# First attention layer: the turning of queries and keys shared between VectorE and GpSimd

## The chip, the core and the metric

The kernel runs on one core of a Trainium2 chip. The metric is device time in microseconds (us) of one execution, as a median of runs. The engines are TensorE (PE in the profile: matrix products and transposes; PEld are its weight loads), VectorE (DVE), ScalarE (ACT), GpSimd (POOL) and SyncE (SP, which here only issues transfers). Each engine works through its own queue in order and meets the others at semaphores.

## The reference, cut to what matters

The program is several layers deep on 256 rows of width 2048; only the first mixing layer is touched. It projects the normalised rows, turns queries and keys by their positions (rotary embedding), scores keys with a small index head, keeps the best 64 of each row, and does two kinds of attention:

```python
def rope(t, pos):
    half = t.shape[-1] // 2
    inv = ROPE_THETA ** (-jnp.arange(half, dtype=F32) / half)
    ang = pos.astype(F32)[:, None] * inv[None, :]
    cos = jnp.cos(ang)[None, :, None, :]
    sin = jnp.sin(ang)[None, :, None, :]
    tf = t.astype(F32)
    t1, t2 = tf[..., :half], tf[..., half:]
    return jnp.concatenate([t1 * cos - t2 * sin, t2 * cos + t1 * sin], axis=-1).astype(t.dtype)
...
dots = jnp.einsum('bqhd,bsd->bqhs', iqb, ikf) * (IDX_DIM ** -0.5)
score = jnp.einsum('bqh,bqhs->bqs', iwb * (IDX_HEADS ** -0.5), jax.nn.relu(dots))
```

What is turned in each row: 10 queries and 1 key of 128 columns, 6 queries and 6 keys of 128 columns, and 16 queries and 1 key of 64 columns for the index.

## The kernel before, in words

All layers share one stream of weights (`Stream`, `mm` in the code). A weight matrix is cut into tiles of 512 columns, a tile into chunks of 256 rows. SP loads a chunk (`_load`), ACT rounds it to a high part (`_hi`, L149), DVE subtracts that from the chunk to make a low part (`_lo`, L156), and TensorE does 12 products with the two parts (`pe`, L238). The loading ring holds 6 chunks, the rings of high and low parts 3 each; ACT and DVE run up to 2 chunks ahead of TensorE. A layer's own work on an engine is written out by hand with calls `mm.pe(pe, n)`, `mm.act(act, n)`, `mm.dve(dve, n)` between, each of which moves the stream n chunks on at that place of that engine's queue. `Pace` spreads a number of chunks evenly over a number of places.

`even_mix` is the first mixing layer. Its rows lie as two halves of 128 (m = 0, 1) in `pr`. The order in the stage that the change touches:

- SP loads the projected rows and eight constants (the last is `ident`), then moves the weight stream on.
- DVE waits for all of these. Then, for m = 0 and m = 1, it takes three groups of heads (704, 768 and 544 columns wide). A group is four products into `t1` to `t4` (L882 to L885), a wait, a difference and a sum back into `pr` (L886, L887), and a wait. After each group `rope_pace.dve` moves the stream on: seven chunks over six places, one after each group and two after the last. After the third group come two small instructions, `iw` (L890) and `ikk` (L891), and the second of them raises `roped`.
- TensorE does the same seven chunks (`mm.pe(pe, n_rope)`), then `turner.turn(pe, jobs)`: 18 jobs of up to four transposes (L317), nine for m = 0, which wait for `roped` to be 1, then nine for m = 1, which wait for 2. ACT copies each job's result out (L328). When all are copied, the score products begin (L843), and everything after them follows in TensorE's order: scores, the choice of keys (on DVE), then the attention heads.
- ACT does its seven chunks, then the copies. GpSimd has nothing to do in `even_mix`.

In DVE's code the last lines of the half decide what TensorE waits for:

```python
                        rope_pace.dve(dve)

                    V.tensor_scalar(iw[:, m, :], ...)
                    st.tell(V.tensor_copy(ikk[:, m, :] ...), roped)
```

`st.tell` raises a semaphore behind an instruction and lets the engine wait for it; `st.link` does that with the engine's own one.

Of the kernel before, what the change touches and what calls it, by code (L numbers as in the profile page):

```python
# [13 lines left out]
ALU = mybir.AluOpType  # L14
ACT = mybir.ActivationFunctionType
AX_X = mybir.AxisListType.X
P = 128
SEQ = 256
MT = SEQ // P
# [707 lines left out]
HD = 128  # L727
N_A, N_B, N_I, DI = 10, 6, 16, 64
# [4 lines left out]
C_IQ = C_VA + HD  # L733
C_IK = C_IQ + N_I * DI
C_IW = C_IK + DI
# [6 lines left out]
def even_mix(nc, name, C, mm, needed, behind, proj, y):  # L742

    SC = float(HD) ** -0.5
    with Phase(nc, name) as ph:
# [7 lines left out]
        count = ph.sb("count", [P, MT, SEQ])  # L753
        ident = ph.sb("ident", [P, P])
        W = 2 * N_B * HD
        t1 = ph.sb("t1", [P, W // 2])
        t2 = ph.sb("t2", [P, W // 2])
        t3 = ph.sb("t3", [P, W // 2])
        t4 = ph.sb("t4", [P, W // 2])
        ikk = ph.sb("ikk", [P, MT, 2 * DI])  # L760
        qkT = ph.sb("qkT", [P, N_A + 1 + 2 * N_B, SEQ])
        iT = ph.sb("iT", [P, N_I // 2 + 1, SEQ])
# [2 lines left out]
        score = ph.sb("score", [P, MT, SEQ])  # L765
        top8 = ph.sb("top8", [P, 8])
        sel = ph.sb("sel", [P, MT, SEQ])
        x_in, const_in, roped, dots_full, dots_relu, added, chosen, own_v, stored = (ph.sem(s) for s in (
            "x_in", "const_in", "roped", "dots_full", "dots_relu", "added", "chosen", "own_v", "stored"))
        prv = proj.rearrange("(m p) n -> p m n", p=P)  # L770

        def heads(m, c0, n, w=HD):
# [3 lines left out]
        for m in range(MT):  # L776
            cols = slice(m * P, (m + 1) * P)
            srcs = heads(m, 0, N_A + 1) + heads(m, C_QB, 2 * N_B)
            for g in range(0, len(srcs), 4):
                part = srcs[g:g + 4]  # L780
                jobs.append((part, qkT[:, g:g + len(part), cols], (roped, m + 1)))
            srcs = heads(m, C_IQ, N_I // 2) + [ikk[:, m, :]]
            for g in range(0, len(srcs), 4):
                part = srcs[g:g + 4]
                jobs.append((part, iT[:, g:g + len(part), cols], (roped, m + 1)))

        units = []
        for m in range(MT):
# [17 lines left out]
        dots = [(m, h) for m in range(MT) for h in range(N_I)]  # L806
        n_all = ticks(behind)
        n_rope, n_dots, n_top = n_all * 5 // 16, n_all // 4, n_all * 3 // 16
        rope_pace = Pace(mm, n_rope, 3 * MT)
        dots_pace = Pace(mm, n_dots, len(dots))  # L810
        top_pace = Pace(mm, n_top, MT * (TOPK // 8))
        soft_pace = Pace(mm, n_all - n_rope - n_dots - n_top, len(units) + 3)

        with nc.Block() as block:
            @block.sync
            def _(sp):
                mm.wait_stored(sp, needed)
                for m in range(MT):
                    sp.dma_start(pr[:, m, :], prv[:, m, 0:EVEN_MIX]).then_inc(x_in, 16)
                for t, c in ((cos, "cos"), (sin, "sin"), (cosi, "cosi"), (sini, "sini"), (causal, "causal"),  # L820
                             (band, "band"), (count, "count")):
                    sp.dma_start(t[:, :, :], C[c].rearrange("(m p) n -> p m n", p=P)).then_inc(const_in, 16)
                sp.dma_start(ident[:, :], C["ident"]).then_inc(const_in, 16)
                mm.sp(sp, n_all)
                mm.sp_out(sp)
                sp.wait_ge(soft.o_done, len(units))
                yv = y.rearrange("(m p) n -> p m n", p=P)
                sp.dma_start(yv[:, :, 0:N_A * HD], pr[:, :, 0:N_A * HD]).then_inc(stored, 16)
                sp.dma_start(yv[:, :, N_A * HD:D], pr[:, :, C_QB:C_QB + N_B * HD]).then_inc(stored, 16)
                sp.wait_ge(stored, 32)  # L830

            @block.tensor
            def _(pe):
                mm.pe(pe, n_rope)
                pe.wait_ge(const_in, 128)
                turner.turn(pe, jobs)
                turner.all_copied(pe, len(jobs))
                for n, (m, h) in enumerate(dots):
                    ns = (m + 1) * P
                    r = slice((h % 2) * DI, (h % 2 + 1) * DI)  # L840
                    if n >= 2:
                        pe.wait_ge(dots_relu, n - 1)
                    nc.tensor.matmul(soft.lg_ps[n % 2][:, 0:ns], iT[r, h // 2, m * P:(m + 1) * P],  # L843
                                     iT[r, N_I // 2, 0:ns], start=True, stop=True).then_inc(dots_full, 1)
                    dots_pace.pe(pe)
                mm.pe(pe, n_top)
                pe.wait_ge(dots_relu, len(dots))
                pe.wait_ge(chosen, 1)
                soft.tensor(pe, soft_pace)

            @block.scalar
            def _(act):
                mm.act(act, n_rope)
                turner.copy(act, jobs)
                for n, (m, h) in enumerate(dots):
                    ns = (m + 1) * P
                    act.wait_ge(dots_full, n + 1)
                    if n >= 4:
                        act.wait_ge(added, n - 3)
                    nc.scalar.activation(relu[:, n % 4, 0:ns], soft.lg_ps[n % 2][:, 0:ns], ACT.Relu,  # L860
                                         scale=float(DI) ** -0.5).then_inc(dots_relu, 1)
                    dots_pace.act(act)
                mm.act(act, n_top)
                soft.scalar(act, soft_pace)
                mm.act_out(act)

            @block.vector
            def _(dve):
                st = Steps(dve, own_v)
                V = nc.vector  # L870
                dve.wait_ge(x_in, 16 * MT)
                dve.wait_ge(const_in, 128)
                for m in range(MT):
                    for c0, n, w, co, si in ((0, N_A + 1, HD, cos, sin), (C_QB, 2 * N_B, HD, cos, sin),
                                             (C_IQ, N_I + 1, DI, cosi, sini)):
                        hw = w // 2
                        x = pr[:, m, c0:c0 + n * w].rearrange("p (h d) -> p h d", h=n)
                        a, b = x[:, :, 0:hw], x[:, :, hw:w]
                        cb = co[:, m, :].unsqueeze(1).broadcast_to([P, n, hw])
                        sb_ = si[:, m, :].unsqueeze(1).broadcast_to([P, n, hw])  # L880
                        tv = [t[:, 0:n * hw].rearrange("p (h d) -> p h d", h=n) for t in (t1, t2, t3, t4)]
                        V.tensor_tensor(tv[0], a, cb, ALU.mult)  # L882
                        V.tensor_tensor(tv[1], b, sb_, ALU.mult)
                        V.tensor_tensor(tv[2], b, cb, ALU.mult)
                        st.link(V.tensor_tensor(tv[3], a, sb_, ALU.mult))  # L885
                        V.tensor_tensor(a, tv[0], tv[1], ALU.subtract)  # L886
                        st.link(V.tensor_tensor(b, tv[2], tv[3], ALU.add))  # L887
                        rope_pace.dve(dve)

                    V.tensor_scalar(iw[:, m, :], pr[:, m, C_IW:C_IW + N_I], float(N_I) ** -0.5, None, ALU.mult)  # L890
                    st.tell(V.tensor_copy(ikk[:, m, :].rearrange("p (a d) -> p a d", a=2),  # L891
                                          pr[:, m, C_IK:C_IK + DI].unsqueeze(1).broadcast_to([P, 2, DI])), roped)
                for n, (m, h) in enumerate(dots):
                    ns = (m + 1) * P
                    dve.wait_ge(dots_relu, n + 1)
                    if h == 0:
                        i = V.tensor_scalar(score[:, m, 0:ns], relu[:, n % 4, 0:ns], iw[:, m, 0:1], None, ALU.mult)
                    else:
                        i = V.scalar_tensor_tensor(score[:, m, 0:ns], relu[:, n % 4, 0:ns], iw[:, m, h:h + 1],
                                                   score[:, m, 0:ns], ALU.mult, ALU.add)  # L900
                    st.tell(i, added)
                    dots_pace.dve(dve)
                for m in range(MT):
                    ns = (m + 1) * P
                    s = score[:, m, 0:ns]
                    st.link(V.tensor_tensor(s, s, causal[:, m, 0:ns], ALU.add))
                    for _ in range(TOPK // 8):
                        st.link(V.max(top8[:, :], s))
                        st.link(V.match_replace(s, top8[:, :], s, TAKEN))
                        top_pace.dve(dve)  # L910
                    st.link(V.tensor_scalar(s, s, TAKEN / 2, None, ALU.is_lt))
                    st.link(V.tensor_scalar(s, s, -NEG, NEG, ALU.mult, ALU.add))
                    st.link(V.tensor_tensor(sel[:, m, 0:ns], s, causal[:, m, 0:ns], ALU.add))
                dve.sem_inc(chosen, 1)
                soft.vector(dve, soft_pace)
# [2012 lines left out]
```

## Time and profile before

| | us |
|---|---|
| median of 3 runs | 2782.49 |
| lowest, highest run | 2782.40, 2784.75 |
| the profiled execution | 2787.1 |
| its span, first to last instruction | 2785.3 |
| mean granted TensorE clock, share of full speed | 0.944 |

The profile is of one execution, so sums of durations are held against its time. Times in rows count from the start of its span. A row of the timeline gives start, duration, engine, line, operation, the tile written and the tiles read, and in brackets how long the engine had been idle and what released it. A matmul's end is modelled; a start is not.

### The profile page before, as it was taken

How to read it: one execution, taken by the hardware profiler on the slowest of the kernel's cores; microseconds unless marked ns; L12 is line 12 of the kernel's file. 1: busy time of each engine (PE TensorE's matmuls, PEld its weight loads, DVE VectorE, ACT ScalarE, POOL GpSimd, SP SyncE). 2: the span in 40 equal slices, each digit the busy share in tenths (PEclk: the TensorE clock that was granted, in tenths of full speed). 3: DMA queues.
4: the chain of work that ended last, by engine and by line, in shares of the span. 5: the costliest groups of instructions: out<-in, count | busy, mean ns of one | idle time of the engine just before them, and what ended most of it. 6: DMA issues, size and time to landing. Idle time of an engine off the chain costs nothing. (4 is left out here: it accounts for less than half of the span.)

```text
span 2785.3 us, 31171 instructions
## 1 busy us (share of the span) xinstructions
PE 2439.2 (88%) x12188; PEld 2014.2 (72%) x12188; DVE 1617.1 (58%) x2295; ACT 1080.9 (39%) x1470; POOL 96.2 (3%) x161
## 2 busy tenths in 40 slices
PE   6989577899999587998999989897999899879997
PEld 5777355788888477776878777785678788767875
DVE  4588666554443254546877585545954544546764
ACT  4433144444443554452232463223543222225443
POOL 0100000100000001000000100001010000010100
PEclk9999799999999899998999999998999999989998
DMA  6667531865566236666554643238684232257763
GB/s 212 203 221 250 200 104 42 307 207 204 204 221 221 103 98 220 229 206 234 167 174 136 216 136 114 91 93 298 217 292 136 78 116 87 73 197 242 254 188 117
DMA packets 225938, 494.82 MB, mean 178 GB/s; under 512 B 16064, under 2 KB 34592, under 8 KB 220672
## 3 DMA queue, kind: packets, MB, share of 16 engines
q1 hardware_dynamic: 206592, 398.54, 42.6%
q0 software_dynamic: 19200, 94.28, 9.3%
q8 instruction: 97, 1.59, 0.2%
q14 instruction: 49, 0.40, 0.0%
HBM read 429.27 MB, written 63.51 MB: 177 GB/s over the span
## 5 line engine op out<-in xcount | busy, mean ns | idle before, releaser
L156 DVE TENSOR_TENSOR mm_lo<-mm_raw,mm_hi 128x1024 fp32r<-128x1024 f32 (+4 forms) x664 | 791.4, 1198 | 580.0 <-ACT mm_hi L149 572.7
L149 ACT CAST mm_hi<-mm_raw 128x1024 fp32r<-128x1024 f32 (+4 forms) x664 | 680.5, 1028 | 1000.9 <-PE mm_acc L238 928.7
L238 PE MATMUL mm_acc<-mm_hi,mm_aT_hi 128*128 128x512 f32 (+4 forms) x2176 | 892.5, 410 | 140.6 <-DVE mm_lo L156 91.7
L238 PE MATMUL mm_acc<-mm_lo,mm_aT_hi 128*128 128x512 f32 (+4 forms) x2176 | 861.1, 396 | 0.0
L238 PE MATMUL mm_acc<-mm_hi,mm_aT_lo 128*128 128x512 f32 (+4 forms) x2176 | 860.1, 395 | 0.0
L238 PEld LDWEIGHTS mm_acc<-mm_hi,mm_aT_hi 128*128 128x128 f32 x2176 | 427.3, 196 | 247.3 <-issue 68.4
L238 PEld LDWEIGHTS mm_acc<-mm_hi,mm_aT_lo 128*128 128x128 f32 x2176 | 425.2, 195 | 85.4
L238 PEld LDWEIGHTS mm_acc<-mm_lo,mm_aT_hi 128*128 128x128 f32 x2176 | 427.7, 197 | 74.6 <-issue 1.0
L200 ACT ACTIVATE mm_stage<-mm_acc,mm_row_scale 128x512 f32<-128x512 f32 (+4 forms) x128 | 79.5, 674 | 103.0 <-PE mm_acc L238 103.0
L238 PE MATMUL mm_acc<-mm_hi,in_yT_hi 128*128 128x512 f32 x256 | 102.8, 402 | 3.6 <-DVE mm_lo L156 3.6
L238 PE MATMUL mm_acc<-mm_lo,in_yT_hi 128*128 128x512 f32 x256 | 101.9, 398 | 0.0
L238 PE MATMUL mm_acc<-mm_hi,in_yT_lo 128*128 128x512 f32 x256 | 101.2, 395 | 0.0
L238 PE MATMUL mm_acc<-mm_hi,tail_bT_hi 128*128 128x512 f32 x224 | 90.5, 404 | 1.9 <-DVE mm_lo L156 1.9
L238 PE MATMUL mm_acc<-mm_hi,tail_bT_lo 128*128 128x512 f32 x224 | 90.0, 402 | 0.0
L238 PE MATMUL mm_acc<-mm_lo,tail_bT_hi 128*128 128x512 f32 x224 | 89.9, 401 | 0.0
L1233 ACT COPY rwk_MTt<-rwk_bank 128x512 f32<-128x512 f32 x48 | 26.7, 587 | 136.5 <-PE rwk_bank L1208 135.1
L2487 PEld LDWEIGHTS s_y<-s_CT,s_q 128*128 128x128 f32 x512 | 62.0, 192 | 3.0 <-issue 0.3
L238 PEld LDWEIGHTS mm_acc<-mm_hi,in_yT_hi 128*128 128x128 f32 x256 | 48.5, 190 | 15.8 <-DVE mm_lo L156 4.5
L2487 PE MATMUL s_y<-s_CT,s_q 128*128 128x32 f32 x512 | 59.8, 271 | 0.0
L238 PEld LDWEIGHTS mm_acc<-mm_hi,in_yT_lo 128*128 128x128 f32 x256 | 48.4, 189 | 11.5
L238 PEld LDWEIGHTS mm_acc<-mm_lo,in_yT_hi 128*128 128x128 f32 x256 | 48.6, 190 | 10.8
L1217 DVE TENSOR_TENSOR rwk_inv_x<-rwk_bank,rwk_joins 128x256 f32<-128x256 f32 x48 | 20.1, 423 | 60.7 <-PE rwk_bank L1190 60.6
(581 smaller groups left out, 2469.8 us busy)
## 6 DMA issues: line engine op xcount, KB each, us to landing
mm_raw<-in_w_in SPq DMA_DIRECT2D x456, 512.0 KB, 5.2
mm_raw<-in_w_out SPq DMA_DIRECT2D x96, 512.0 KB, 5.2
proj<-mm_stage SPq DMA_DIRECT2D x57, 512.0 KB, 3.1
mm_raw<-in_w_branch SPq DMA_DIRECT2D x48, 512.0 KB, 5.3
mm_raw<-in_w_in SPq DMA_DIRECT2D x32, 416.0 KB, 4.7
home_tab<-s5t_tab POOLq DMA_DIRECT2D x4, 2048.0 KB, 7.7
s_tab<-home_tab POOLq DMA_DIRECT2D x8, 1024.0 KB, 5.6
odd_pr<-proj SPq DMA_DIRECT2D x2, 3076.0 KB, 14.8
```

What stands on the lines that cost most here:

```text
L149: self.nc.scalar.copy(self.hi[:, c % RING, :, 0:t.w], self.raw[:, c % RAW, :, 0:t.w]).then_inc(self.hi_done, 1)
L156: self.nc.vector.tensor_tensor(self.lo[:, c % RING, :, 0:t.w], self.raw[:, c % RAW, :, 0:t.w], self.hi[:, c % RING, :, 0:t.w].bitcast(F32) ...
L200: last = self.nc.scalar.activation(self.stage[:, s, m, 0:t.w], self.acc[s][m][:, 0:t.w], ACT.Copy, scale=self.row_scale[:, t.scale, m:m + 1])
L238: last = nc.tensor.matmul(self.acc[s][m][:, 0:t.w], t.aT[a][:, k, m * P:(m + 1) * P], b[:, c % RING, k - k0, 0:t.w], start=(k == 0 and fir ...
L1217: V.tensor_tensor(self.x[:, i, :].rearrange("p (h s) -> p h s", h=QUAD), self.xb[i][:, 0:QUAD * HW].rearrange("p (h s) -> p h s", h=QUAD), ...
L1233: self.nc.scalar.copy(mT[i], self.tb[i]).then_inc(self.t_done, 1)
L2487: last = T.matmul(o, q[:, j % 2, part, m * P:(m + 1) * P], CT[:, c, j // 4, w], start=(k == 0), stop=(k == 3))
```

## The change

- `t1` to `t4` get a part of their own for each half of the rows.
- The body of DVE's loop becomes a function `rope(V, st, m, done, pass_point)`, the same six instructions for each group and the same two small ones.
- DVE calls it for m = 0 only. GpSimd, which waits for the same transfers, calls it for m = 1, with a semaphore of its own (`own_p`) for its waits and with `roped1` to say that it is done.
- The nine jobs of m = 1 on TensorE wait for `roped1` to be 1 in place of `roped` to be 2.
- `rope_pace` spreads the seven chunks over three places: two, two and three after DVE's three groups. GpSimd moves no chunks.

```diff
-        t1 = ph.sb("t1", [P, W // 2])
+        t1 = ph.sb("t1", [P, MT, W // 2])
...
-                jobs.append((part, qkT[:, g:g + len(part), cols], (roped, m + 1)))
+                jobs.append((part, qkT[:, g:g + len(part), cols], ((roped, roped1)[m], 1)))
...
-        rope_pace = Pace(mm, n_rope, 3 * MT)
+        rope_pace = Pace(mm, n_rope, 3)
...
+        def rope(V, st, m, done, pass_point):
+
+            for c0, n, w, co, si in ((0, N_A + 1, HD, cos, sin), (C_QB, 2 * N_B, HD, cos, sin),
+                                     (C_IQ, N_I + 1, DI, cosi, sini)):
...
+                tv = [t[:, m, 0:n * hw].rearrange("p (h d) -> p h d", h=n) for t in (t1, t2, t3, t4)]
+                V.tensor_tensor(tv[0], a, cb, ALU.mult)
+                V.tensor_tensor(tv[1], b, sb_, ALU.mult)
+                V.tensor_tensor(tv[2], b, cb, ALU.mult)
+                st.link(V.tensor_tensor(tv[3], a, sb_, ALU.mult))
+                V.tensor_tensor(a, tv[0], tv[1], ALU.subtract)
+                st.link(V.tensor_tensor(b, tv[2], tv[3], ALU.add))
+                pass_point()
+
+            V.tensor_scalar(iw[:, m, :], pr[:, m, C_IW:C_IW + N_I], float(N_I) ** -0.5, None, ALU.mult)
+            st.tell(V.tensor_copy(ikk[:, m, :].rearrange("p (a d) -> p a d", a=2),
+                                  pr[:, m, C_IK:C_IK + DI].unsqueeze(1).broadcast_to([P, 2, DI])), done)
+
         with nc.Block() as block:
+            @block.gpsimd
+            def _(pool):
+                pool.wait_ge(x_in, 16 * MT)
+                pool.wait_ge(const_in, 128)
+                rope(nc.gpsimd, Steps(pool, own_p), 1, roped1, lambda: None)
+
...
-                for m in range(MT):
...
+                rope(V, st, 0, roped, lambda: rope_pace.dve(dve))
```

## Rows read from the trace of the kernel before

**Rows 1.** The page's first part: busy us, share of the span, instructions.

```profile
PE 2439.2 (88%) x12188; PEld 2014.2 (72%) x12188; DVE 1617.1 (58%) x2295; ACT 1080.9 (39%) x1470; POOL 96.2 (3%) x161
```

**Rows 2.** Timeline of DVE, just before and in the stage.

```profile
284.87 3.50 DVE L156 TENSOR_TENSOR mm_lo<-mm_raw,mm_hi 128x1024 fp32r<-128x1024 f32 x3
...
312.65 0.89 DVE L882 TENSOR_TENSOR even_t<-even_pr,even_cos 128x704 f32<-128x704 f32 x1 [24.28 <-DMA even_ident<-in_const_ident]
313.46 0.88 DVE L883 TENSOR_TENSOR even_t<-even_pr,even_sin 128x704 f32<-128x704 f32 x1
...
317.71 1.23 DVE L156 TENSOR_TENSOR mm_lo<-mm_raw,mm_hi 128x1024 fp32r<-128x1024 f32 x1
318.85 0.95 DVE L882 TENSOR_TENSOR even_t<-even_pr,even_cos 128x768 f32<-128x768 f32 x1
...
324.30 1.22 DVE L156 TENSOR_TENSOR mm_lo<-mm_raw,mm_hi 128x1024 fp32r<-128x1024 f32 x1
325.44 0.72 DVE L882 TENSOR_TENSOR even_t<-even_pr,even_cosi 128x544 f32<-128x544 f32 x1
...
329.49 1.22 DVE L156 TENSOR_TENSOR mm_lo<-mm_raw,mm_hi 128x1024 fp32r<-128x1024 f32 x1
...
330.96 0.89 DVE L882 TENSOR_TENSOR even_t<-even_pr,even_cos 128x704 f32<-128x704 f32 x1
...
350.17 0.22 DVE L891 COPY even_ikk<-even_pr 128x128 f32<-128x128 f32 x1
```

**Rows 3.** Timeline of TensorE in the stage: first matmuls of chunks, then transposes and score products.

```profile
318.99 0.79 PE L238 MATMUL mm_acc<-mm_hi,mm_aT_hi 128*128 128x512 f32 x1 [17.05 <-DVE mm_lo L156]
...
325.58 0.76 PE L238 MATMUL mm_acc<-mm_hi,mm_aT_hi 128*128 128x512 f32 x1 [2.08 <-DVE mm_lo L156]
...
329.80 0.40 PE L238 MATMUL mm_acc<-mm_hi,mm_aT_lo 128*128 128x512 f32 x1
330.77 0.50 PE L238 MATMUL mm_acc<-mm_hi,mm_aT_hi 128*128 128x512 f32 x1 [0.58 <-DVE mm_lo L156]
...
337.30 0.79 PE L238 MATMUL mm_acc<-mm_hi,mm_aT_hi 128*128 128x512 f32 x1 [3.53 <-DVE mm_lo L156]
...
343.89 0.50 PE L238 MATMUL mm_acc<-mm_hi,mm_aT_hi 128*128 128x512 f32 x1 [1.11 <-DVE mm_lo L156]
...
346.77 1.03 PE L317 MATMUL even_turn<-even_ident,even_pr 128*128 128x128 f32 x8
...
352.80 1.06 PE L317 MATMUL even_turn<-even_ident,even_pr 128*128 128x128 f32 x8 [0.19 <-ACT even_iT L328]
...
359.03 0.49 PE L843 MATMUL even_lg_ps<-even_iT 64*128 64x128 f32 x4 [0.35 <-ACT even_iT L328]
```

**Rows 4.** Who waited for whom from 312 to 360: total us, times, longest.

```profile
PE mm_acc L238 <- DVE mm_lo L156: 24.3, 5, 17.0
```

**Rows 5.** Busy us (instructions) of each engine, granted clock, DMA share, GB/s, in the stage.

```profile
312.65:359.03 46.38, 29.56 (x124) 21.67 (x124) 37.29 (x47) 13.08 (x22) 0.00 (x0) 0.79 0.26 80
```

**Rows 6.** Timeline of POOL: its longest instruction, and those around the stage.

```profile
105.86 1.69 POOL L2257 DMA_DIRECT2D s5t_bre<-in_s_b_re  x1
...
285.20 0.53 POOL L2266 DMA_DIRECT2D home_tab<-s5t_tab  x1 [31.48 <-DVEq L2392]
492.33 0.72 POOL L532 DMA_DIRECT2D in_at<-y  x1 [206.60 <-POOLq L54]
```

**Rows 7.** Groups of DVE by line and shape: count, busy us, mean ns, idle before.

```profile
L906 DVE TENSOR_TENSOR even_score<-even_score,even_causal 128x256 f32<-128x256 f32 x1 | 0.4, 424 | 0.0
L906 DVE TENSOR_TENSOR even_score<-even_score,even_causal 128x128 f32<-128x128 f32 x1 | 0.3, 285 | 0.0
L911 DVE TENSOR_SCALAR even_score<-even_score 128x256 f32<-128x256 f32 x1 | 0.3, 284 | 0.0
L911 DVE TENSOR_SCALAR even_score<-even_score 128x128 f32<-128x128 f32 x1 | 0.2, 219 | 0.0
```

More of the change, by code:

```diff
@@ L755, in even_mix @@
         W = 2 * N_B * HD
-        t1 = ph.sb("t1", [P, W // 2])
-        t2 = ph.sb("t2", [P, W // 2])
-        t3 = ph.sb("t3", [P, W // 2])
-        t4 = ph.sb("t4", [P, W // 2])
+        t1 = ph.sb("t1", [P, MT, W // 2])
+        t2 = ph.sb("t2", [P, MT, W // 2])
+        t3 = ph.sb("t3", [P, MT, W // 2])
+        t4 = ph.sb("t4", [P, MT, W // 2])
         ikk = ph.sb("ikk", [P, MT, 2 * DI])
@@ L767, in even_mix @@
         sel = ph.sb("sel", [P, MT, SEQ])
-        x_in, const_in, roped, dots_full, dots_relu, added, chosen, own_v, stored = (ph.sem(s) for s in (
-            "x_in", "const_in", "roped", "dots_full", "dots_relu", "added", "chosen", "own_v", "stored"))
+        x_in, const_in, roped, dots_full, dots_relu, added, chosen, own_v, own_p, roped1, stored = (ph.sem(s) for s in (
+            "x_in", "const_in", "roped", "dots_full", "dots_relu", "added", "chosen", "own_v", "own_p", "roped1", "stored"))
         prv = proj.rearrange("(m p) n -> p m n", p=P)
@@ L784, in even_mix @@
                 part = srcs[g:g + 4]
-                jobs.append((part, iT[:, g:g + len(part), cols], (roped, m + 1)))
+                jobs.append((part, iT[:, g:g + len(part), cols], ((roped, roped1)[m], 1)))
         units = []
@@ L812, in even_mix @@
         soft_pace = Pace(mm, n_all - n_rope - n_dots - n_top, len(units) + 3)
-        with nc.Block() as block:
+        def rope(V, st, m, done, pass_point):
+            for c0, n, w, co, si in ((0, N_A + 1, HD, cos, sin), (C_QB, 2 * N_B, HD, cos, sin),
+                                     (C_IQ, N_I + 1, DI, cosi, sini)):
+                hw = w // 2
+                x = pr[:, m, c0:c0 + n * w].rearrange("p (h d) -> p h d", h=n)
+                a, b = x[:, :, 0:hw], x[:, :, hw:w]
+                cb = co[:, m, :].unsqueeze(1).broadcast_to([P, n, hw])
+                sb_ = si[:, m, :].unsqueeze(1).broadcast_to([P, n, hw])
+                tv = [t[:, m, 0:n * hw].rearrange("p (h d) -> p h d", h=n) for t in (t1, t2, t3, t4)]
[9 more added lines that the diff above has]
+                                  pr[:, m, C_IK:C_IK + DI].unsqueeze(1).broadcast_to([P, 2, DI])), done)
+        with nc.Block() as block:
+            @block.gpsimd
[3 more added lines that the diff above has]
+                rope(nc.gpsimd, Steps(pool, own_p), 1, roped1, lambda: None)
             @block.sync
@@ L872, in _ @@
                 dve.wait_ge(const_in, 128)
-                for m in range(MT):
[L874 to L892, printed above, removed]
+                rope(V, st, 0, roped, lambda: rope_pace.dve(dve))
                 for n, (m, h) in enumerate(dots):
```

## The prediction

> **What bounds the kernel now.** I read the busy table first: TensorE 88% of the span, GpSimd (POOL) 3% [rows 1]. For the whole program TensorE is the engine to relieve, and POOL has room. But the change touches one stage of about 46 us, so I went to the timeline of that stage, engine by engine.
>
> VectorE (DVE) starts to turn at 312.65, when the last constant has landed, and runs almost without a gap until 350.2 [rows 2]. Each group of six instructions is followed by a subtraction at L156 that prepares one weight chunk for TensorE. From start to start, group and all its waits included, the 704-wide group takes 317.71 - 312.65 = 5.06 us, the 768-wide 324.30 - 318.85 = 5.45, the 544-wide 329.49 - 325.44 = 4.05, together 14.56 for one half of the rows; a subtraction takes 318.85 - 317.71 = 1.14.
>
> TensorE has seven weight chunks to do here. Two of them are done before DVE starts; the third to seventh start at 318.99, 325.58, 330.77, 337.30 and 343.89, each just after its subtraction, then the transposes follow without a gap: first half at 346.77, second at 352.80, first score product at 359.03 [rows 3]. TensorE waits 24.3 us in all for L156, 17.0 of it before the third chunk [rows 4]. So DVE sets this stage: seven chunks are late because their subtractions stand behind the turning. TensorE does not wait for the second half's turned rows: they are ready at 350.4, it comes to them at 352.80. The granted clock over the stage is 0.79 [rows 5], between its levels of 1.2 and 2.4 GHz (0.5 and 1.0): after each idle stretch TensorE starts at the lower. A late microsecond here is late for good: the transposes, the score products and the choice of keys follow in one order on TensorE.
>
> **The change, part by part.**
>
> *Removed from DVE:* 18 turning instructions, 14.56 us, and two small ones (between the last subtraction of the first half and the second half's start: 330.96 - 329.49 - 1.14 = 0.33). Left in DVE's stage: 18 turning instructions (14.56), seven subtractions before it (now 2, 2 and 3 behind the three groups: 7 x 1.14 = 8.0), two small ones: 22.9 us, against 37.7 now (312.65 to 350.4). The same seven subtractions are made in both kernels.
>
> *Added to POOL:* the 18 instructions and the two small ones. No row shows POOL doing arithmetic on a wide tile. Bound below: DVE's own 14.56 + 0.33 = 14.9; to be quicker POOL would have to read faster than any row on DVE shows [rows 7]. Bound above: nothing on POOL in the trace is longer than 1.69 us for one instruction (a transfer's issue, L2257) [rows 6]; with that on top of DVE's time each, 14.9 + 20 x 1.69 = 48.7. I take 0.72 on top, what POOL needs for an instruction over a whole 128-row tile (L532) [rows 6], because that has the shape of what is added: 1.56 us (704), 1.63 (768), 1.395 (544), in sum 27.5, and 1.8 for the small two: 29.3. As an estimate from the Trainium skill (GPSIMD Engine Reference, 3.1), 4.497 us for 2048 columns, the 18 would take 26.6; no run here shows it.
>
> *Waits and queues.* POOL issued its last transfer at 285.20 and its next comes at 492.33 [rows 6], so nothing stands behind the 20 instructions on POOL, and no transfer is moved. SP's queue is untouched. TensorE's waits for the second half now go to POOL; behind them stand all nine transposes of that half and the score products. The four larger buffers cost no time.
>
> *Do the two engines run side by side?* This decides the sign. The rows on DVE's own reading: a two-input instruction needs 424 - 285 = 139 ns for 128 more columns, a one-input one 284 - 219 = 65 [rows 7]. So DVE reads about two columns in a step whether from one or two inputs, and a two-input instruction is at that ceiling for its whole length. All 18 turning instructions and all subtractions are of this form. POOL's 18 read two inputs of the same rows too. Either POOL has paths of its own or it takes time from DVE; the first is not seen anywhere, the second fits a ceiling. The issue of a transfer on POOL at 285.20 took its usual 0.53 inside a 3.50 us stretch of L156 [rows 2, 6], which speaks for side by side, but that instruction reads no tile. I therefore forecast that they take turns, instruction by instruction.
> By the Trainium skill (SBUF — State Buffer, Who interferes with whom) a DVE instruction with two inputs in SBUF and a GpSimd instruction that reads SBUF block each other for a whole instruction. By that rule the sum is the one that follows; without it the stage would come out as in the first rival. No row here shows the two together.
>
> *Sum with turns.* Each DVE instruction is followed by one of POOL's:
> 6 of 704: 5.06 + 6 x 1.56 = 14.4, to 327.1. Two subtractions with two 768-wide: 2.3 + 3.3 = 5.6, to 332.6. Four of 768 with four of 768: 3.6 + 6.5 = 10.2, to 342.8. Two of 768 with two of 544: 1.8 + 2.8 = 4.6, to 347.4. Two subtractions with two of 544: 2.3 + 2.8 = 5.1, to 352.5. Two of 544 with two of 544: 1.35 + 2.8 = 4.1, to 356.6. POOL's eighteen are then through, its small ones by 358.4. DVE has four of 544 left (2.7, to 359.3), then the seventh chunk's subtraction (1.14, to 360.5).
> TensorE: chunks five and six get their subtractions near 350 and 352.5 and are done by 358; the seventh starts at 360.6 after some 2.7 us idle and takes 4.5, as the chunk that began at 325.58 after 2.08 idle did (to 330.1) [rows 3]. The transposes begin at 365.1 instead of 346.77: 18.3 later. Their own 12.3 us (346.77 to 359.03) are unchanged, POOL's half is ready long before, and DVE's two remaining subtractions and small ones end by 363.2. So +18.3 us. Ends: with POOL at 14.9 the seventh subtraction comes 12.9 sooner, +5.4; with POOL's 18 at 14.56 + 18 x 1.69 = 45.0, 17.5 later, +35.8.
>
> The profiled execution took 2787.1 us, 4.6 above the median of 2782.49; the step is the same on both. Forecast: 2782.5 + 18.3 = **2800.8 us**.
>
> **Rivals.**
>
> *1. Side by side (faster).* DVE: group one to 317.71, subtractions to 320.0, group two to 325.4, subtractions five and six by 327.7 (the sixth needs ACT's copy, which follows the third chunk), group three to 331.8, the seventh to 332.9. TensorE's seventh chunk runs 333.0 to 335.9, transposes of the first half to 341.9; POOL is ready at 312.65 + 29.3 = 342.0, just in time; the second half's 6.2 us end at 348.2, against 359.03: -10.8, 2771.7. For it: POOL idle for 206 us, TensorE's 24.3 us of waiting. Against it: DVE's reading ceiling. It decides at POOL's pace: ready before 352.8, where the second half starts now, means at most (352.8 - 312.65 - 1.8) / 18 = 2.13 us each. At the upper bound (48.7) POOL would be ready at 361.4, and even this gives +8.6.
>
> *2. DVE keeps its pace and POOL gets in only behind it.* DVE's back-to-back starts (0.81 us apart for instructions of 0.89) [rows 2] leave no opening. DVE is through at 335.6, POOL's 29.3 follow to 364.9, the second half's transposes to 371.1: +12.1, 2794.6.
>
> *3. Little comes of it.* The two overlap in part, so that the second half is ready 0 to 10 us later than now, or POOL alone runs near 2.1 to 2.4 us each. The gain on the chunks and the late second half offset each other: within 5.6 us of 2782.5.
>
> **How the numbers follow.** A measurement of this kernel can tell about 0.2%, 5.6 us, from no change. Turns 0.62; POOL behind DVE 0.13; side by side 0.15; little 0.10. The first two are the slower side, 0.75: the ceiling in rows 7 speaks for both, and both give more than 5.6 except at the very lowest price of POOL. Side by side keeps 0.15 because no row shows both engines at work. The range has to hold the first two with their bounds, +5.4 to +35.8, and some of the third: 2785 to 2818. Left out are side by side and the part of the third below 2785, about 0.2.
>
> **What would show it.** Right: in the stage, DVE's turning instructions appear stretched or set apart, 1.5 to 2.5 us from start to start in place of 0.68 to 0.91 on the mean of a group, while POOL is at work, and at the old pace after it has ended; the seventh chunk on TensorE near 360.6 in place of 343.89; transposes from about 365; score products near 377. Step by step wrong: if DVE's starts stay 0.81 apart from the first instruction on and POOL's eighteen end near 340, the first rival holds, transposes begin near 336. If DVE is undisturbed and POOL's instructions come only after 335, the second. If POOL's end stands between 352 and 360 with DVE undisturbed, its price was the matter, not the turns. The whole is wrong if the first score product comes before 359.

## The result, and the profile after

The changed kernel takes 2796.11 us at the median (2794.89 to 2802.48, 5 runs) against 2782.49 for the kernel before (now also 5 runs, 2780.45 to 2789.57): a ratio of 1.0049, with a 95% interval of 1.0032 to 1.0067. It is slower, by 13.6 us. The forecast was 2800.8 in a range of 2785 to 2818; the measured time lies inside.

The two profiled executions differ by less (spans of 2793.6 and 2785.3 us), because one execution differs from the next by some microseconds (the five of the kernel before lie 9 us apart). So I measure the stage by itself: from DVE's first turning instruction to TensorE's first score product, and, one step further, to the store of the layer's output.

The busy table of the page, after:

```profile
PE 2430.6 (87%) x12188; PEld 2009.4 (72%) x12188; DVE 1627.8 (58%) x2275; ACT 1081.4 (39%) x1470; POOL 138.9 (5%) x181
```

POOL has gained 20 instructions and 42.7 us, DVE has lost 20 instructions [rows 1] and yet is busier by 10.7 us. That alone says that DVE's remaining instructions became longer. Timeline of DVE in the stage, after (`rope` now stands at L824 to L829, the small instructions at L832 and L833):

```profile
314.83 0.89 DVE L824 TENSOR_TENSOR even_t<-even_pr,even_cos 128x704 f32<-128x704 f32 x1 [24.00 <-DMA even_ident<-in_const_ident]
315.64 2.35 DVE L825 TENSOR_TENSOR even_t<-even_pr,even_sin 128x704 f32<-128x704 f32 x1
317.92 2.35 DVE L826 TENSOR_TENSOR even_t<-even_pr,even_cos 128x704 f32<-128x704 f32 x1
...
327.13 5.33 DVE L156 TENSOR_TENSOR mm_lo<-mm_raw,mm_hi 128x1024 fp32r<-128x1024 f32 x2
332.38 2.57 DVE L824 TENSOR_TENSOR even_t<-even_pr,even_cos 128x768 f32<-128x768 f32 x1
...
354.99 1.89 DVE L826 TENSOR_TENSOR even_t<-even_pr,even_cosi 128x544 f32<-128x544 f32 x1
356.80 0.71 DVE L827 TENSOR_TENSOR even_t<-even_pr,even_sini 128x544 f32<-128x544 f32 x1
...
358.94 3.50 DVE L156 TENSOR_TENSOR mm_lo<-mm_raw,mm_hi 128x1024 fp32r<-128x1024 f32 x3
```

And of POOL:

```profile
314.88 2.37 POOL L824 TENSOR_TENSOR even_t<-even_pr,even_cos 128x704 f32<-128x704 f32 x1 [26.67 <-DMA even_ident<-in_const_ident]
317.22 2.30 POOL L825 TENSOR_TENSOR even_t<-even_pr,even_sin 128x704 f32<-128x704 f32 x1
319.49 2.31 POOL L826 TENSOR_TENSOR even_t<-even_pr,even_cos 128x704 f32<-128x704 f32 x1
...
354.44 1.85 POOL L829 TENSOR_TENSOR even_pr<-even_t 128x544 f32<-128x544 f32 x1
...
356.96 0.71 POOL L833 COPY even_ikk<-even_pr 128x128 f32<-128x128 f32 x1
```

Here is what to see. DVE's first instruction runs at its old 0.89 us; POOL's first, 0.05 later, takes 2.37. From then on both engines start a product about every 2.27 us; before, DVE's came in steps of 0.81 [rows 2]. Neither is idle in the records: each duration holds the wait for the other. That lasts until POOL's eighteenth instruction ends at 356.29. DVE's third instruction of the last group started at 354.99 and still took 1.89; the fourth, at 356.80, takes 0.71 again. In between DVE has 18 stretched instructions, four of them subtractions at L156, beside POOL's 18: the two engines have taken turns, one instruction each, from the first to the last. That both read the same tables is not the cause: the subtractions share no tile with POOL, and two of them took 5.33 us where two undisturbed ones take 2.36 (at 347.81 in the kernel before).

What it does to TensorE, timeline after:

```profile
349.24 0.79 PE L238 MATMUL mm_acc<-mm_hi,mm_aT_hi 128*128 128x512 f32 x1 [11.35 <-DVE mm_lo L156]
...
360.22 0.50 PE L238 MATMUL mm_acc<-mm_hi,mm_aT_hi 128*128 128x512 f32 x1 [2.41 <-DVE mm_lo L156]
...
363.10 1.03 PE L317 MATMUL even_turn<-even_ident,even_pr 128*128 128x128 f32 x8
...
369.14 1.06 PE L317 MATMUL even_turn<-even_ident,even_pr 128*128 128x128 f32 x8 [0.19 <-ACT even_iT L328]
...
375.37 0.49 PE L871 MATMUL even_lg_ps<-even_iT 64*128 64x128 f32 x4 [0.35 <-ACT even_iT L328]
```

The waits of TensorE for L156 between 314 and 376, total, times, longest:

```profile
PE mm_acc L238 <- DVE mm_lo L156: 39.1, 3, 25.4
```

These were 24.3 us before [rows 4]. The seventh chunk starts 45.4 us after DVE's first instruction, 31.2 before [rows 2, 3]; the first score product 60.54, 46.38 before: +14.2. The layer's output is stored 14.0 later, close to the 13.6 us between the medians. SyncE's timeline, the store of the output, after:

```profile
499.45 0.47 SPq L856 DMA_DIRECT2D y<-even_pr  x1
```

and before:

```profile
483.31 0.47 SPq L828 DMA_DIRECT2D y<-even_pr  x1
```

499.45 - 314.83 = 184.6 against 483.31 - 312.65 = 170.7.

### The profile page after: what moved, and what is told of

Same layout as the page of the kernel before. It is cut to its first block and busy times, and to the rows that moved or that the text cites. A ratio compares the mean times of both kernels' runs of the same rounds, so it can differ in the third digit from the quotient of the medians.

```text
span 2793.6 us, 31172 instructions
## 1 busy us (share of the span) xinstructions
PE 2430.6 (87%) x12188; PEld 2009.4 (72%) x12188; DVE 1627.8 (58%) x2275; ACT 1081.4 (39%) x1470; POOL 138.9 (5%) x181
## 5 line engine op out<-in xcount | busy, mean ns | idle before, releaser
L156 DVE TENSOR_TENSOR mm_lo<-mm_raw,mm_hi 128x1024 fp32r<-128x1024 f32 (+4 forms) x664 | 796.4, 1206 | 577.6 <-ACT mm_hi L149 570.3
L238 PEld LDWEIGHTS mm_acc<-mm_hi,in_yT_lo 128*128 128x128 f32 x256 | 48.4, 189 | 11.4
L238 PEld LDWEIGHTS mm_acc<-mm_lo,in_yT_hi 128*128 128x128 f32 x256 | 48.6, 190 | 10.7
```

Source lines behind the costliest of these rows:

```text
L156: self.nc.vector.tensor_tensor(self.lo[:, c % RING, :, 0:t.w], self.raw[:, c % RAW, :, 0:t.w], self.hi[:, c % RING, :, 0:t.w].bitcast(F32) ...
L238: last = nc.tensor.matmul(self.acc[s][m][:, 0:t.w], t.aT[a][:, k, m * P:(m + 1) * P], b[:, c % RING, k - k0, 0:t.w], start=(k == 0 and fir ...
```

## The experiments

The theory: an instruction of DVE with two inputs in SBUF and an instruction of POOL that reads SBUF are never served at once, so what POOL does beside DVE is added to DVE's time. The rivals: the new pace of the chunks costs something; POOL is slow by itself; any instruction of POOL, or any instruction of DVE, is held up; or a smaller share of POOL would be hidden. In all runs the stage is counted from DVE's first instruction to the first score product. Five of the seven kernels below were run once; there the stage tells more than the total, which varies from run to run.

**The new pace alone.** POOL does nothing, DVE turns both halves:

```diff
-            @block.gpsimd
-            def _(pool):
-                pool.wait_ge(x_in, 16 * MT)
-                pool.wait_ge(const_in, 128)
-                rope(nc.gpsimd, Steps(pool, own_p), 1, roped1, lambda: None)
...
                 rope(V, st, 0, roped, lambda: rope_pace.dve(dve))
+                rope(V, st, 1, roped1, lambda: None)
```

> Keeps the new pace of the chunks (two, two, three behind the first half's groups) and the new waits of the transposes, and lets DVE turn both halves; GpSimd does nothing. Theory (the two engines take turns at reading two inputs, and that alone makes the change slower): DVE's starts stay 0.81 to 0.87 us apart, first half ready 22.9 us after DVE's first turning instruction, second half 37.8, first score product after 44.1 us (46.4 before, 60.5 after the change); about 2780 us. Rival (the pace of the chunks costs something): the stage stays above 46.4 us.

Measured: ratio to the kernel before 0.9999 (0.9987 to 1.0011), the stage 45.0 us. Timelines of DVE and TensorE:

```profile
318.11 0.89 DVE L824 TENSOR_TENSOR even_t<-even_pr,even_cos 128x704 f32<-128x704 f32 x1 [24.69 <-DMA even_ident<-in_const_ident]
318.92 0.88 DVE L825 TENSOR_TENSOR even_t<-even_pr,even_sin 128x704 f32<-128x704 f32 x1
```

```profile
355.93 4.37 PE L317 MATMUL even_turn<-even_ident,even_pr 128*128 128x128 f32 x20 [8.67 <-DVE even_ikk L833]
...
363.12 0.49 PE L865 MATMUL even_lg_ps<-even_iT 64*128 64x128 f32 x4 [0.36 <-ACT even_iT L328]
```

So the pace costs nothing; it saves 1.4 us in the stage, too little to be told in the whole. The 0.9 us that the stage lies over the 44.1 expected come after the 8.67 us in which TensorE has nothing to do: the second half's transposes take 7.2 us there instead of 6.2.

**POOL after DVE.** Nothing is left out; the two only never turn at the same time:

```diff
                 pool.wait_ge(const_in, 128)
+                pool.wait_ge(roped, 1)
                 rope(nc.gpsimd, Steps(pool, own_p), 1, roped1, lambda: None)
```

> As the changed kernel, but GpSimd waits until DVE has finished the first half, so that the two never turn at the same time. Theory (turns): DVE's starts 0.81 to 0.87 us apart; GpSimd alone takes what its starts in the changed kernel leave after taking off DVE's share, 2.27 - 0.81 = 1.46 us for 704 columns, about 1.6 for 768 and 1.16 for 544, in sum 25.3, with the small ones 26.6; second half ready 49.5 us after DVE's start, first score product after 55.8 us, about 2792 us. Rival (GpSimd is that slow by itself): its starts stay 2.27 us apart, 41 us in all, first score product after some 70 us, 2806 us.

Measured: 2789.06 us in a single run, the stage 60.0 us (314.24 to 374.25). Timelines of POOL and TensorE:

```profile
337.26 1.69 POOL L824 TENSOR_TENSOR even_t<-even_pr,even_cos 128x704 f32<-128x704 f32 x1 [49.79 <-DVE even_ikk L833]
338.92 1.67 POOL L825 TENSOR_TENSOR even_t<-even_pr,even_sin 128x704 f32<-128x704 f32 x1
340.56 1.67 POOL L826 TENSOR_TENSOR even_t<-even_pr,even_cos 128x704 f32<-128x704 f32 x1
...
349.06 1.80 POOL L825 TENSOR_TENSOR even_t<-even_pr,even_sin 128x768 f32<-128x768 f32 x1
350.82 1.80 POOL L826 TENSOR_TENSOR even_t<-even_pr,even_cos 128x768 f32<-128x768 f32 x1
...
366.27 0.28 POOL L833 COPY even_ikk<-even_pr 128x128 f32<-128x128 f32 x1
```

```profile
374.25 0.49 PE L872 MATMUL even_lg_ps<-even_iT 64*128 64x128 f32 x4 [0.36 <-ACT even_iT L328]
```

Alone, POOL's starts are 1.64 us apart for 704 columns and 1.76 for 768, and the whole half takes 337.26 to 366.55, 29.3 us. So POOL was not that slow by itself; the 2.27 us held DVE's share. But 1.46, which I had got by taking DVE's 0.81 off, was too little by 0.18: a turn of both costs 2.27 where the two alone need 2.45. Some 0.18 us of each pair does overlap.
The stage is nearly as long as in the changed kernel (60.0 and 60.5), but it is made up differently, so the agreement is in part chance. Here it is DVE's half with its subtractions (23.0), POOL's half (29.3) and the second half's transposes (7.6). In the changed kernel it is the turns up to the seventh subtraction (45.25), that chunk (2.9) and the transposes of both halves (12.3). Letting both engines work at once gained nothing over letting one follow the other; the output, too, is stored equally late (184.2 us after DVE's start, 184.6 in the changed kernel). The 4 us over the expectation are POOL's price (2.7) and the transposes after 23.25 us in which TensorE was idle (7.6 instead of 6.2).

**POOL writes but doesn't read.** DVE as in the first run, both halves through the first part of the four buffers; beside it POOL does

```diff
+                for n in (704, 768, 544):
+                    for i in range(6):
+                        last = nc.gpsimd.memset((t1, t2, t3, t4)[i % 4][:, 1, 0:n], 0.0)
+                        if i in (3, 5):
+                            sp_.link(last)
```

> DVE turns both halves as in the first run; beside it GpSimd does 18 instructions of the same widths and in the same groups that read nothing (they fill unused parts of the four buffers with zero). Theory (what is shared is reading): DVE's starts stay 0.81 to 0.87 us apart, first score product after 44.1 us. Rival (any GpSimd instruction on a wide tile holds DVE up): DVE's first instructions lie 1.3 us or more apart, stage 50 us or more.

**POOL reads one input.** The same with

```diff
-                        last = nc.gpsimd.memset((t1, t2, t3, t4)[i % 4][:, 1, 0:n], 0.0)
+                        last = nc.gpsimd.tensor_copy((t1, t2, t3, t4)[i % 4][:, 1, 0:n], pr[:, 1, C_VB:C_VB + n])
```

> DVE turns both halves as in the first run; beside it GpSimd does 18 copies of the same widths, one input each, into unused parts of the four buffers. Theory (any reading by GpSimd takes turns with DVE's two-input instructions): GpSimd's copies and DVE's instructions alternate, DVE's starts about 1.5 us apart, stage near 58 us, about 2794 us. Rival (only GpSimd instructions with two inputs hold DVE up): DVE's starts stay 0.81 to 0.87 us apart, stage 44.1 us.

Measured, 2785.07 and 2792.47 us in a single run each; stages of 45.7 and 54.5 us. Timelines of DVE, POOL and TensorE with the fills (POOL's row joins all eighteen under the shape of the first):

```profile
313.72 0.89 DVE L824 TENSOR_TENSOR even_t<-even_pr,even_cos 128x704 f32<-128x704 f32 x1 [23.87 <-DMA even_ident<-in_const_ident]
314.53 0.88 DVE L825 TENSOR_TENSOR even_t<-even_pr,even_sin 128x704 f32<-128x704 f32 x1
```

```profile
313.74 11.38 POOL L844 MEMSET even_t<- 128x704 f32 x18 [26.51 <-DMA even_ident<-in_const_ident]
```

```profile
359.43 0.49 PE L876 MATMUL even_lg_ps<-even_iT 64*128 64x128 f32 x4 [0.35 <-ACT even_iT L328]
```

and with the copies, where DVE's first instruction starts at 314.01:

```profile
314.82 1.46 DVE L825 TENSOR_TENSOR even_t<-even_pr,even_sin 128x704 f32<-128x704 f32 x1
316.20 1.45 DVE L826 TENSOR_TENSOR even_t<-even_pr,even_cos 128x704 f32<-128x704 f32 x1
```

```profile
314.05 25.79 POOL L844 COPY even_t<-even_pr 128x704 f32<-128x704 f32 x18 [26.70 <-DMA even_ident<-in_const_ident]
```

```profile
368.55 0.49 PE L876 MATMUL even_lg_ps<-even_iT 64*128 64x128 f32 x4 [0.36 <-ACT even_iT L328]
```

Eighteen fills in 11.4 us leave DVE's 0.81 untouched. Eighteen copies stretch it to 1.38, the same pattern as with two inputs but with a smaller step, 0.57 us for POOL's part. I had expected 0.7 for it, which is most of the 3.5 us by which my stage was too long. What the engines share is reading, not writing.

**DVE reads only one input in SBUF.** The sines and cosines of the first half go to PSUM first (four copies, 0.57 us); the twelve products take them from there:

```diff
+                    cb = psum[:, o:o + hw].unsqueeze(1).broadcast_to([P, n, hw])
+                    sb_ = psum[:, o + hw:o + w].unsqueeze(1).broadcast_to([P, n, hw])
```

> As the changed kernel, but DVE first copies the sines and cosines of the first half into PSUM, so that its 12 products have one input in SBUF and one in PSUM; its 6 differences and sums and its 7 subtractions at L156 still have both in SBUF. Theory (a turn is taken only where DVE reads two inputs from SBUF): the 12 products run beside GpSimd, starts 0.8 to 1.0 us apart; the differences, sums and subtractions still come 1.8 to 2.7 us apart while GpSimd is at work; first score product about 53 us after DVE's first instruction instead of 60.5. Rival (any DVE instruction that reads SBUF waits for GpSimd): the products stay 2.3 us apart, stage 60 us or more.

Measured: 2789.55 us in a single run; the stage 53.6 us (317.03 to 370.60). Timeline of DVE:

```profile
317.60 0.89 DVE L828 TENSOR_TENSOR even_t<-even_pr,even_lg_ps 128x704 f32<-128x704 f32 x1
318.41 0.88 DVE L829 TENSOR_TENSOR even_t<-even_pr,even_lg_ps 128x704 f32<-128x704 f32 x1
...
320.92 1.85 DVE L832 TENSOR_TENSOR even_pr<-even_t 128x704 f32<-128x704 f32 x1
322.69 2.35 DVE L833 TENSOR_TENSOR even_pr<-even_t 128x704 f32<-128x704 f32 x1
```

and of POOL in the same microseconds:

```profile
318.72 1.68 POOL L829 TENSOR_TENSOR even_t<-even_pr,even_sin 128x704 f32<-128x704 f32 x1
...
321.98 2.31 POOL L831 TENSOR_TENSOR even_t<-even_pr,even_sin 128x704 f32<-128x704 f32 x1
```

and TensorE's first score product:

```profile
370.60 0.49 PE L875 MATMUL even_lg_ps<-even_iT 64*128 64x128 f32 x4 [0.35 <-ACT even_iT L328]
```

The four products and POOL's instructions run side by side, each at the pace it has alone. At the first difference, whose two inputs lie in SBUF, both are stretched. This separates the theory from "any DVE instruction". By the Trainium skill (SBUF — State Buffer, Who interferes with whom) the block needs two SBUF inputs on DVE and a reading instruction on GpSimd; these three runs agree with each part: DVE's steps are 0.81 us beside fills, 1.38 beside copies, and 0.81 with one input in PSUM.

**A smaller share.** POOL turns only the last group of the second half, DVE the rest:

```diff
-                rope(nc.gpsimd, Steps(pool, own_p), 1, roped1, lambda: None)
+                rope(nc.gpsimd, Steps(pool, own_p), 1, roped1, lambda: None, (2,))
...
                 rope(V, st, 0, roped, lambda: rope_pace.dve(dve))
+                rope(V, st, 1, None, lambda: None, (0, 1))
+                dve.sem_inc(roped, 1)
```

> GpSimd turns only the third group of the second half (six instructions of 544 columns and the two small ones); DVE turns the first half and the other two groups of the second. Theory (turns): GpSimd's six lie beside DVE's first six and cost DVE about 1.1 us each, 6.6 in all, while it is spared 4.4 us; second half ready after 40 us, first score product 47.3 us after DVE's start, against 45.0 with DVE alone: no split of this work gains. Rival (most of GpSimd's work is hidden when it is small enough): second half ready after 33.4 us, first score product near 40.6 us, 4.4 us better than DVE alone.

The cut leaves out that DVE's products all go through the first part of the four buffers, and that the transposes of the second half wait for DVE's signal only. POOL was through at 328.64, 26 us before them, so this changed no time.

Measured: 2785.92 us in a single run, the stage 47.3 us (314.54 to 361.86). Timelines of DVE and TensorE:

```profile
315.35 2.01 DVE L827 TENSOR_TENSOR even_t<-even_pr,even_sin 128x704 f32<-128x704 f32 x1
317.28 2.01 DVE L828 TENSOR_TENSOR even_t<-even_pr,even_cos 128x704 f32<-128x704 f32 x1
```

```profile
361.86 0.49 PE L875 MATMUL even_lg_ps<-even_iT 64*128 64x128 f32 x4 [0.40 <-ACT even_iT L328]
```

DVE's step is 1.93 us, 1.12 for POOL's 544 columns; it is charged 1.12 for work that costs it 0.68 itself. The turns predict the stage to the tenth, and its middle too (second half ready after 40.1 us, 40 expected). A smaller share loses less but does not gain. Other shares were not run; each of POOL's instructions costs DVE more than the one that it is spared (1.46 against 0.84 for 704 columns), which speaks against them all.

**A version that beats both.** In the first run TensorE stood still for 8.67 us between the transposes of the two halves. Two weight chunks, whose low parts are ready by then, go there, and the attention heads later get two fewer:

```diff
-        soft_pace = Pace(mm, n_all - n_rope - n_dots - n_top, len(units) + 3)
+        n_more = 2
+        soft_pace = Pace(mm, n_all - n_rope - n_more - n_dots - n_top, len(units) + 3)
...
-                turner.turn(pe, jobs)
+                turner.turn(pe, jobs[:len(jobs) // MT])
+                mm.pe(pe, n_more)
+                turner.turn(pe, jobs[len(jobs) // MT:])
```

ACT's copies are split in the same way, and DVE does the two subtractions after the second half.

> A version that might beat both: DVE turns both halves with the new pace as in the first run, and TensorE does two more weight chunks between the transposes of the two halves, where it stood idle for 8.67 us; the attention heads later get two chunks less, and DVE makes the two extra subtractions after the second half. Theory (the idle stretch is real time that nothing else uses): first score product 44.3 to 45 us after DVE's start, and the two chunks missing later, 2.75 us each, come off the rest: 2777 us, 0.27% under the kernel before. Rival (the chunks filled idle time later as well): no difference from the first run, 2783.7 us.

Measured: 2779.32 us at the median against 2786.67 for the kernel before in the same runs, a ratio of 0.9977 (0.9966 to 0.9988). Timelines of DVE, TensorE and SyncE:

```profile
314.04 0.89 DVE L825 TENSOR_TENSOR even_t<-even_pr,even_cos 128x704 f32<-128x704 f32 x1 [24.27 <-DMA even_ident<-in_const_ident]
```

```profile
351.86 6.75 PE L317 MATMUL even_turn<-even_ident,even_pr 128*128 128x128 f32 x31 [3.24 <-DVE even_ikk L834]
...
359.57 0.49 PE L868 MATMUL even_lg_ps<-even_iT 64*128 64x128 f32 x4 [0.35 <-ACT even_iT L328]
```

```profile
477.86 0.47 SPq L851 DMA_DIRECT2D y<-even_pr  x1
```

The idle stretch is down to 3.24 us, the stage is 45.5 us with nine chunks in it instead of seven, and the output is stored 163.8 us after DVE's first instruction: 6.8 sooner than before. With the new pace alone it was stored after 169.2, so the two chunks are worth 5.4 us, close to twice the 2.75 expected, and the pace the rest. What the layer lacked was not a second engine for the turning but TensorE work for the time in which DVE turns.

## Why the prediction was right

Its steps, in order.

- *DVE sets the stage, through the subtractions.* Right, although five chunks were late for it and not seven (two were done before DVE started): TensorE's wait for L156 grew from 24.3 to 39.1 us, and its wait for POOL's half never came: POOL was through at 357.67, the transposes came to it at 369.14.
- *POOL's price.* 29.3 us were taken for the 20 instructions, and 29.3 were measured where POOL ran alone. The parts were off both ways: 704 and 768 columns were priced at 1.56 and 1.63 (1.64 and 1.76 measured), the two small instructions at 1.8 (0.5 measured); the 18 together at 27.5 (28.8). That the total agrees is luck: it was built on the 0.72 us of a transfer's issue, which is no arithmetic, and the errors of the parts cancel. From the 4.497 us for 2048 columns of the Trainium skill (GPSIMD Engine Reference, 3.1) an estimate of 1.55 for 704 follows, 6% under the 1.64 measured.
- *Side by side or in turns.* Right, and the order of the turns, pair by pair, was as written out. The reason given, that DVE's two-input instructions are at its reading ceiling, is borne out in part. The fill and copy runs show that reading is what is shared, and the PSUM run shows that it takes two inputs in SBUF on DVE. The ceiling itself is not shown: by [rows 7] a DVE instruction with one input would be at it too, and no run put a wide one of that kind, with its input in SBUF alone, beside POOL. Nor does a ceiling say why one engine holds the other for a whole instruction.
- *The sum.* 18.3 us were forecast for the stage, 14.2 came. The path was right; two of its terms were too large. "Each DVE instruction is followed by one of POOL's" added the full times, 0.84 and 1.56 for 704 columns, but a pair takes 2.27 us, because some of it overlaps. So the seventh chunk's subtraction ended 45.25 us after DVE's start (358.94 + 1.14 - 314.83) instead of 47.85: 2.6 us. And the seventh chunk was to take 4.5 us, as the one after 2.08 us of idling did; it took 2.9 (360.22 to 363.10): 1.6 us. Together 4.2. Behind the second term stands "after each idle stretch TensorE starts at the lower" clock, which the rows of the kernel before do not say: after 0.58 and 1.11 us of idling the first matmuls took 0.50 us, not 0.76 to 0.79, and the seventh chunk itself took 2.88 (343.89 to 346.77) [rows 3].
- *The rivals.* "Side by side" needed DVE's starts to stay 0.81 apart; they did not. "POOL only behind DVE" fell with the first pair; run by itself it costs the stage 13.6 us (60.0 - 46.4), against 12.1 in its estimate. The total alone could not have told it from the turns (13.6 and 14.2 us); DVE's starts did. "Little comes of it" is outside the interval.

## What to carry to other kernels

Before work goes from VectorE to GpSimd, look at what both read: if VectorE's instructions there have two inputs in SBUF and GpSimd's read SBUF too, their times add up but for a little, and in this kernel GpSimd's was the longer. Look at starts, not at durations or busy shares, to see it: in this profile both engines look fully busy while each waits for the other. If the engine that waits (TensorE here) has other work in the same kernel, moving that work into the wait can give what the second engine could not.

## What the runs showed of the hardware that was not expected

A pair of turns is shorter than its parts by about 0.18 us (2.27 against 0.81 + 1.64), so a little of GpSimd's instruction lies beside VectorE's.

The granted clock after idling did not go by the length of the idle stretch alone. Busy us of the engines and granted clock (the first figure after POOL's) of the seventh chunk after the change, which followed 2.41 us of idling:

```profile
360.22:363.10 2.88, 2.88 (x12) 2.31 (x13) 2.43 (x4) 0.00 (x0) 0.00 (x0) 1.00 0.59 176
```

of the fourth chunk before, which followed 2.08:

```profile
325.58:330.20 4.62, 4.61 (x12) 3.34 (x12) 4.55 (x7) 0.00 (x0) 0.00 (x0) 0.63 0.40 113
```

and of the seventh chunk before, which followed 1.11:

```profile
343.89:346.77 2.88, 2.88 (x13) 2.31 (x14) 2.85 (x5) 0.04 (x1) 0.00 (x0) 1.00 0.59 172
```

The first and the third ran at 2.4 GHz throughout, the second began at 1.2 GHz. Ahead of the idle stretch TensorE had worked 8.56 us on two chunks in the first case, 4.5 us on one in the second, 5.5 us on one in the third. What decides it was not tried.
